# A prompt's expert slots in two halves: v rows in scan and attention, the second u rows in output projection and query

## The edit

The 128 slots of a prompt tile (q 0 and q 3) are handled as two parts of 64: u rows of part 0, v rows of part 0, u rows of part 1, v rows of part 1. A v fetch then brings 64 slots of two tokens instead of 128 slots of one, and `wcol` gets two columns per fetch with the other token's rows zero. The number and size of fetches stay, and so do the DVE and PE instructions for each. Each part has its own gelu, gate product, copy of h2 to `pv` and closing sum into x. The indices of part 0 are ready after half of the prompt's query heads. The sample tiles stay whole. SAMPLE_WEAVE is set anew: of 64 steps, 16 lie in norm, projection and the chunk stages (u, part 0), 16 in scan, Fourier mixer and attention (v, part 0), 16 in output projection and the first query points (u, part 1), and 16 in the rest of query and top-k (v, part 1). Before it was 32 of u, the last behind the Fourier mixer, and 32 of v.

```diff
+def parts_of(q):
+
+    return 2 if q in (0, 3) else 1
+
+
+def rows_of(q):
+    return SLOTS // parts_of(q)
+
+
+def steps_of(q):
+    return rows_of(q) // STEP
...
-    "norm1": ([1], 1), "proj": ([1, 1, 0, 1, 1, 0, 1, 0, 1, 0, 0, 1, 0, 1, 0, 1, 0, 1, 0], 1),
-    "intra0": ([1, 1, 0, 1, 1, 1, 1, 1, 1, 0], 0), "intra1": ([1, 1, 0, 1, 1, 1, 0, 1, 1, 0], 0),
-    "scan": ([1, 0, 0, 1, 0, 0, 1, 0], 0), "fnet": ([], 1), "attp": ([1, 1], 0), "att0": ([0, 2, 0], 0), "att1": ([0, 2, 0], 0), "out": ([0, 0, 0, 1, 0, 0, 1], 0),
-    "query": ([3] + [0, 1, 1, 1] * 2 + [1, 1, 1, 1] * 2, 1), "topk0": ([5], 0), "topk1": ([1], 0)}
+    "norm1": ([1], 1), "proj": ([1, 0, 1, 0, 1, 0, 1, 0, 0, 0, 1, 0, 1, 0, 0, 1, 0, 1, 0], 0),
+    "intra0": ([0, 1, 0, 1, 0, 1, 0, 0, 0, 0], 0), "intra1": ([0, 1, 0, 1, 0, 1, 0, 0, 0, 0], 0),
+    "scan": ([1, 1, 0, 1, 1, 1, 1, 1], 0), "fnet": ([], 1), "attp": ([1, 1], 0), "att0": ([0, 1, 1], 1),
+    "att1": ([0, 1, 1], 1), "out": ([1, 1, 1, 1, 1, 1, 1, 1], 0),
+    "query": ([3] + [1, 1, 2, 1, 0] + [1, 1, 1, 1] * 2 + [1, 1, 1], 1), "topk0": ([4], 0), "topk1": ([0], 0)}
...
-            for q, t in seq_tiles(u - 1):
-                own += [("u", q, t, i, i + 1, (h,)) for i in range(STEPS) for h in range(2)]
-            for q, t in seq_tiles(u - 1):
-                own += [("gelu", q, t)] + [("v", q, t, i, i + 1, (h,)) for i in range(STEPS) for h in range(2)] + [("end", u - 1, q, t)]
+            for part in range(parts_of(seq_tiles(u - 1)[0][0])):
+                for q, t in seq_tiles(u - 1):
+                    own += [("u", q, t, part, i, i + 1, (h,)) for i in range(steps_of(q)) for h in range(2)]
+                for q, t in seq_tiles(u - 1):
+                    own += [("gelu", q, t, part)] + [("v", q, t, part, i, i + 1, (h,)) for i in range(steps_of(q)) for h in range(2)]
+                    own += [("end", u - 1, q, t, part)]
...
-                if n < ahead or own[n][0] in ("gelu", "end", "modsum") and not isinstance(k, str):
+                if n < ahead or own[n][0] in ("gelu", "end", "modsum") and not isinstance(k, str) and k != ("query", 5):
...
-                                o = j * LANES + LANES - 1 - m
+                                o = j * LANES + LANES - 1 - m * parts_of(q)
                                 last = mm(pv[gr * LANES:gr * LANES + LANES, k, :], wcol[:, i % WCOLS, o:o + LANES],
-                                          ring[:, r % RING, k * 512:k * 512 + 512], start=m == 0, stop=m == LANES - 1)
+                                          ring[:, r % RING, k * 512:k * 512 + 512], start=m == 0, stop=m == lanes - 1)
...
+            def fill_wcol(q, c):
+
+                e = parts_of(q)
                 dst = wcol[:, c % WCOLS, LANES - 1:LANES - 1 + STEP * LANES].rearrange("p (m g x) -> p m g x", g=GROUPS, x=LANES)
-                src = wT[:, :].rearrange("p (g m) -> p m g", g=GROUPS)
-                fn(dst[:, :, :, 0], src[:, 2 * c:2 * c + 2, :]).then_inc(wcol_ready, 1)
-
-            def item_gelu(q, t):
-                nv = v_before["v", q]
-                act.wait_ge(*used(rows_before(phase_of["u", q]) + SLOTS - 1))
-                fn(dots[:, t, :], dots[:, t, :], ACT.Gelu).then_inc(*tick("gelu_done", q))
-                act.wait_ge(*done("wT_full", q))
-                fn(wT[:, :], pb[:, 2, 0:P]).then_inc(*tick("wT_copied", q))
-                act.wait_ge(*done("wT_copied", q))
-                if q:
-                    act.wait_ge(*used(rows_before(phase_of["v", q - 1]) + SLOTS - 1))
+                src = wT[:, :].rearrange("p (g m e) -> p m g e", g=GROUPS, e=e)
+                if e == 1:
+                    fn(dst[:, :, :, 0], src[:, 2 * c:2 * c + 2, :, 0]).then_inc(wcol_ready, 1)
+                else:
+                    fn(dst[:, :, :, 0:e], src[:, 2 * c:2 * c + 2, :, :]).then_inc(wcol_ready, 1)
...
-                    gap(u, "query", 4 * k + 4)
+                    gap(u, "query", 4 * k + 4 if k else 5)
...
+                    if k % 2 and nt == 1:
+                        dve.wait_ge(*stepped())
+                        q, t = seq_tiles(u)[0]
+                        dve.tensor_copy(idxu[:, t, slots_of(q, k // 2)], idxrow[:, k // 2, 0:64]).then_inc(*tick("idx_ready", (q, k // 2)))
+                        dve.tensor_copy(idxrow[:, k // 2, 64:128], idxrow[:, k // 2, 0:64]).then_inc(*(tick("idx_rows", u) if k == 3 else step()))
...
+                    dve.tensor_copy(pv[:, :, :], h2_of(t).rearrange("p (a b) -> p a b", a=2)).then_inc(*tick("u_operand", (q, part)))
+                    dve.wait_ge(*done("u_operand", (q, part)))
...
+                s = slots_of(q, part)
+                dve.wait_ge(*done("gelu_done", (q, part)))
+                if parts_of(q) == 2:
+                    tt(dots[:, t, slots_of(q, 1 - part)], dots[:, t, s], gatew[:, t, s], ALU.mult)
+                tt(dots[:, t, s], dots[:, t, s], gatew[:, t, s], ALU.mult).then_inc(*tick("w_ready", (q, part)))
```

More of the change, by code:

```diff
@@ L227, in schedule @@
     for q, t in seq_tiles(3):
-        main.append(("u", q, t, 0, STEPS, (0, 1)))
+        main.append(("u", q, t, 0, 0, STEPS, (0, 1)))
     main += [("xrows", 1), ("xrows", 2)]
     for q, t in seq_tiles(3):
-        main += [("gelu", q, t), ("v", q, t, 0, STEPS, (0, 1)), ("last", q, t)]
+        main += [("gelu", q, t, 0), ("v", q, t, 0, 0, STEPS, (0, 1)), ("last", q, t)]
     main.append(("final",))
@@ L276, in build @@
     for it in side + sched:
-        if it[0] in ("u", "v") and it[:2] not in phase_of:
-            v_before[it[:2]] = sum(k == "v" for k, _ in phase_of)
-            phase_of[it[:2]] = len(phase_of)
+        if it[0] in ("u", "v"):
+            key = (it[0], it[1], it[3])
+            if key not in phase_of:
+                v_before[key] = [(q, part) for kind, q, part in phase_of if kind == "v"]
+                phase_of[key] = sum(rows_of(q) for _, q, _ in phase_of)
     with ExitStack() as ctx:
@@ L453, in token, with rows_before, last_row, fills_before @@
             return s % GROUPS * LANES + s // GROUPS
-        def rows_before(phase):
-            return phase * SLOTS
+        def rows_before(kind, q, part):
+            return phase_of[kind, q, part]
+        def last_row(kind, q, part):
+            return phase_of[kind, q, part] + rows_of(q) - 1
+        def fills_before(q, part):
+            return sum(steps_of(x) for x, _ in v_before["v", q, part])
+        def slots_of(q, part):
+            return slice(rows_of(q) * part, rows_of(q) * part + rows_of(q))
         def landed(r):
@@ L546, in l_of, with item_rows @@
                 return 0 if q < 3 else 1
-            def item_rows(kind, q, t):
-                n = rows_before(phase_of[kind, q])
+            def item_rows(kind, q, part, t):
+                n = rows_before(kind, q, part)
                 if kind == "u":
-                    pool.wait_ge(*done("idx_ready", q))
+                    pool.wait_ge(*done("idx_ready", (q, part)))
                 else:
                     pool.wait_ge(*done("idxT_copied", q))
-                for s in range(SLOTS):
+                for s in range(rows_of(q)):
                     j = (n + s) % RING
@@ L565, in _ @@
                 pool.wait_ge(*done(*seen["last use of block", FIRST - 1]))
-            for kind, q in phase_of:
+            for kind, q, part in phase_of:
                 t = [t for u in range(4) for qq, t in seq_tiles(u) if qq == q][0]
-                item_rows(kind, q, t)
+                item_rows(kind, q, part, t)
         @block.tensor
@@ L1045, in st_query, with item_gelu, item_v @@
                         last.then_inc(*tick("h2_full", (u, i, k)))
-            def item_gelu(q, t):
[L1048 to L1053, removed]
+            def item_gelu(q, t, part):
+                pe.wait_ge(*done("w_ready", (q, part)))
+                take([2], ("wT_copied", (q, part)))
+                tr(pb[:, 2, 0:P], dots[:, t, :]).then_inc(*tick("wT_full", (q, part)))
+            def item_v(q, t, part, i0, i1, halves):
+                n, lanes = rows_before("v", q, part), LANES // parts_of(q)
                 if i0 == 0 and 0 in halves:
                     pe.wait_ge(*used(n - 1))
-                    if nv:
-                        pe.wait_ge(*done("v_summed" if q < 5 else "y_row", (q - 1, 1)))
+                    if v_before["v", q, part]:
+                        pe.wait_ge(*done("v_summed" if q < 5 else "y_row", (v_before["v", q, part][-1], 1)))
                     else:
@@ L1070, in item_v, with item_end @@
                                     pe.wait_ge(*landed(r))
-                                o = j * LANES + LANES - 1 - m
+                                o = j * LANES + LANES - 1 - m * parts_of(q)
                                 last = mm(pv[gr * LANES:gr * LANES + LANES, k, :], wcol[:, i % WCOLS, o:o + LANES],
-                                          ring[:, r % RING, k * 512:k * 512 + 512], start=m == 0, stop=m == LANES - 1)
```

(102 more changed lines are left out.)

20 lines of the change are left out of this document (9 added, 11 removed).

## The computation

```python
def peer(x, w_q, sub_keys, u_tab, v_tab):
    q = (xt @ w_q).astype(f32).reshape(t, PEER_HEADS, 2, PEER_QDIM // 2)
    s = jnp.einsum('thpc,hpkc->thpk', q, sub_keys.astype(f32))
    s_top, i_top = lax.top_k(s, PEER_TOPK)
    ...
    best, pos = lax.top_k(cand, PEER_TOPK)
    idx = jnp.take_along_axis(cand_idx, pos, axis=-1).reshape(t, PEER_HEADS * PEER_TOPK)
    gate = jax.nn.softmax(best, axis=-1).reshape(t, PEER_HEADS * PEER_TOPK)
    ...
        act = jax.nn.gelu(jnp.einsum('ted,td->te', jnp.take(u_tab, ib, axis=0), xb).astype(f32),
                          approximate=False)
        w = (gb * act).astype(x.dtype)
        return jnp.einsum('te,ted->td', w, jnp.take(v_tab, ib, axis=0))

def trunk_layer(x, mod, p, ssd_h0, gdn_h0, kv_ctx):
    h = rmsnorm(x, p['norm1_w']) * (1.0 + sc1) + sh1
    u = h @ p['w_in']
    ...
    y = jnp.concatenate([y_ssd, y_gdn, y_fn, y_att], axis=-1) @ p['w_out']
    x = x + g1 * y
    h2 = rmsnorm(x, p['norm2_w']) * (1.0 + sc2) + sh2
    x = x + g2 * peer(h2, p['peer_w_q'], p['peer_keys'], p['peer_u'], p['peer_v'])
```

## Where the time went without the edit

| | |
|---|---|
| median of three runs | 2624.39 us |
| profiled execution's own time | 2637.35 us |
| its span | 2635.6 us |
| PE busy | 1741.6 us (66%) |
| DVE busy | 1563.3 us (59%) |
| POOL busy | 1452.5 us (55%) |
| ACT busy | 372.9 us (14%) |
| moved by DMA | 959.35 MB, mean 364 GB/s |
| indirect fetches of u and of v rows | 768 and 768 |
| mean granted TensorE clock | 0.831 of full speed |

### One profiled run, no edit

One profiled execution on the slowest core, in us unless ns is written; L12 is line 12 of the kernel. 1 busy time (PEld: TensorE's weight loads), 2 busy tenths in 40 slices (PEclk: granted clock), 3 DMA queues, 4 the chain that ended last, 5 costly groups with the idle time before them and its releaser, 6 DMA issues.

```text
span 2635.6 us, 27950 instructions
## 1 busy us (share of the span) xinstructions
PE 1741.6 (66%) x10250; PEld 1070.4 (41%) x10250; DVE 1563.3 (59%) x4010; ACT 372.9 (14%) x917; POOL 1452.5 (55%) x1540
## 2 busy tenths in 40 slices
PE   6979598778984011079888699868991000088888
PEld 5858477746634011044244188746641000011111
DVE  2314899851689999931108279981499999900000
ACT  3322132121111000010111132211110000000000
POOL 0000455443566676757765645443567777777775
PEclk8989799878996555589999999978995555599999
DMA  9488599766999999999999989866999999999999
GB/s 395 160 326 319 219 421 345 259 227 235 405 410 420 420 420 420 420 361 412 403 415 420 388 330 375 286 226 231 376 411 381 420 420 420 420 420 419 412 420 371
DMA packets 249495, 959.35 MB, mean 364 GB/s; under 512 B 32400, under 2 KB 33680, under 8 KB 231568
## 3 DMA queue, kind: packets, MB, share of 16 engines
q0 software_dynamic: 221184, 805.40, 77.1%
q1 hardware_dynamic: 19584, 142.62, 13.6%
q10 hardware_dynamic: 8592, 9.56, 1.0%
HBM read 955.11 MB, written 2.36 MB: 363 GB/s over the span
## 4 chain that ended last, share of the span: by engine, by line
POOL 26%; PE 24%; DVE 23%; DMA 13%; issue 10%; ACT 2%; ACTq 0%; SPq 0%; POOLq 0%; DVEq 0%
POOL sb_ring L561 26%; PE pb L584 18%; DVE sb_ring L2001 10%; DMA sb_ring<-in_peer_v,sb_idxT 6%; DMA sb_ring<-in_peer_u,sb_idxu 5%; PE pv L584 5%; DMA sb_wring<-in_w_in_blocks 1%; PE pb L587 1%; DVE sb_i16u L1881 1%; DVE sb_big L1572 1%; ACT sb_big L1127 1%; DMA sb_ring<-in_w_mod_blocks 1%; DVE sb_xe L1877 1%; ACT sb_hT L1127 1%; DVE sb_big L1694 1%
## 5 line engine op out<-in xcount | busy, mean ns | idle before, releaser
L561 POOL DMA_INDIRECT sb_ring<-in_peer_u,sb_idxu x768 | 724.7, 944 | 698.7 <-DVE sb_idxT L1969 293.7
L561 POOL DMA_INDIRECT sb_ring<-in_peer_v,sb_idxT x768 | 727.6, 947 | 469.8 <-issue 210.2
L2001 DVE CUSTOM_DVE_ANT_0 sb_ring<-sb_ring,pv 128x1024 f32<-128x1024 f32 x768 | 907.7, 1218 | 29.9 <-DMA sb_ring<-in_peer_u,sb_idxu 22.9
L584 PE MATMUL pv<-sb_ring,sb_wcol 128*32 128x512 f32 x3072 | 645.7, 616 | 75.5 <-DMA sb_ring<-in_peer_v,sb_idxT 67.3
L584 PE MATMUL pb<-sb_hT,sb_wring 128*128 128x256 f32 (+1 forms) x1920 | 372.3, 354 | 49.8 <-ACT sb_big L1127 26.4
L584 PEld LDWEIGHTS pb<-sb_hT,sb_wring 128*128 128x128 f32 x1920 | 319.5, 201 | 122.8 <-issue 73.5
L584 PEld LDWEIGHTS pv<-sb_ring,sb_wcol 128*32 128x32 f32 x3072 | 125.1, 110 | 542.4 <-DMA sb_ring<-in_peer_v,sb_idxT 367.5
L587 PE MATMUL pb<-sb_cst,sb_dots 128*128 128x128 f32 x6 | 2.4, 402 | 409.6 <-DVE sb_dots L2007 409.6
L584 PE MATMUL pb<-sb_big 128*128 128x128 f32 (+1 forms) x1696 | 202.7, 281 | 17.7 <-DVE sb_big L1690 14.2
L584 PEld LDWEIGHTS pb<-sb_big 128*128 128x128 f32 (+1 forms) x1696 | 192.4, 192 | 32.5 <-DVE sb_big L1690 18.0
L2038 DVE TENSOR_TENSOR sb_big<-pv,sb_big 128x512 f32<-128x512 f32 x4 | 2.7, 687 | 318.0 <-PE pv L584 318.0
(11 more groups left out here) (240 smaller groups left out, 1690.0 us busy)
## 6 DMA issues: line engine op xcount, KB each, us to landing
sb_ring<-in_w_mod_blocks SPq DMA_DIRECT2D x38, 1024.0 KB, 7.0
sb_wring<-in_w_in_blocks SPq DMA_DIRECT2D x34, 1024.0 KB, 7.8
sb_wring<-in_w_q_blocks SPq DMA_DIRECT2D x26, 1024.0 KB, 8.0
sb_wring<-in_w_out_blocks SPq DMA_DIRECT2D x14, 1024.0 KB, 7.7
sb_ring<-in_peer_u,sb_idxu POOLq DMA_INDIRECT x768, 10.2
sb_ring<-in_peer_v,sb_idxT POOLq DMA_INDIRECT x768, 8.1
sb_wring<-in_w_mod_blocks SPq DMA_DIRECT2D x10, 1024.0 KB, 7.2
sb_ring<-in_w_in_blocks SPq DMA_DIRECT2D x6, 1024.0 KB, 14.3
```

The source lines that it names most:

```text
L561: pool.indirect_dma_start(ring[:, j, :], None, a["tab_" + kind][l_of(q)], bass.IndirectOffsetOnAxis(ap=of, axis=0)).then_inc(rows_in[j], 16)
L584: return nc.tensor.matmul(out, lhsT, rhs, start=start, stop=stop)
L2001: dve.tensor_tensor_reduce(out=row, in0=row, in1=pv[:, :, :].rearrange("p a b -> p (a b)"), scale=1.0, scalar=0.0, op0=ALU.mult, op1=ALU.a ...
```

## On the chip

Slower: a run takes 1.4% more time than it did.

The changed kernel takes 2661.67 us (median of 4 runs, 2658.47 to 2664.37) against 2625.46 us of the kernel before (4 runs, 2620.61 to 2627.42): a ratio of 1.014, 95% interval 1.0121 to 1.016. It is slower by about 36 us.

What follows compares the result with a forecast made beforehand. DVE and PE, both nearly full in the chunk work, were taken as the bound, not memory. A net 0 to 20 us gained per sample unit plus 6 us made about 26 us off 2624.4: 2598 us, range 2560 to 2636.

Steps and rivals of the forecast that it cites:

- The relief of the chunk stages: Projection and chunk stages of each sample unit: about 62 us less DVE work, of which 15 to 25 us shows as time.
- The cost of sixteen u steps between output projection and top-16: Output projection and start of query: 83 us of DVE over about 90 us, DVE idle before; about 5 us lost net.
- Scan and attention: In scan and attention, v steps replace u steps and more are added; PE has slack in the scan; 8 us allowed.
- The second gelu, operand copy and closing sum: A second set of these per prompt costs about 8 us in short dependent steps.
- the 645.7 us of the v rows: Cost of a v row on PE: 645.7 / 768 = 0.84 us, said to be with its waits.
- The earlier start of the gather in the first layer: The first layer's gather starts halfway through its top-k: some 6 us more gained.
- The other side: u rows delay query's top-16, second-half switches stall PE, chunk stages keep length: 20 us lost per sample unit, 2655 us; slower 0.23.

## Afterwards

### Why the prediction was wrong

In each sample unit (a mixing unit of the sample, with the prompt's expert rows woven into it) the prediction moved DVE's u rows out of projection and chunk stages and into the stretch from output projection to the query's first top-16, and expected a gain. The second sample unit took 481.6 us instead of 462.8 us. The main cause is that stretch: sixteen u steps, 64 rows, made it 98.0 us instead of 80.9 us.

**The relief of the chunk stages was put far too high.** The prediction took 62 us of DVE work (twelve steps of four u rows) out of projection and chunk stages in each sample unit and expected 15 to 25 us of it as time. The second sample unit gave 5.8 us, the first 10.2 us. In the second unit the first chunk stage fell from 40.7 to 35.7 us, and the second went from 57.6 to 58.5 us. A full DVE and a PE busy for 18 to 19 of 20 us had both been read, but only the DVE part could be taken away, and PE had waited for DVE in both chunk stages for only 7.8 us before (6.4 us after, 2.8 us of it for the gate product of the first half, which now lies there). With the u steps gone, the chain there is mostly matmuls (11.00 us for 96 of them, once in each of the four chunk stages), and DVE is idle for up to 14 of 20 us. Beside this the fetches nearly stopped (down to 42 GB/s); that this cost time later is likely, and not shown.

**The cost of sixteen u steps between output projection and top-16 was the step that failed most.** The prediction set 83 us of DVE against a stretch of about 90 us, called DVE idle before, and put the loss at 5 us net. The stretch was 80.9 us long before, and DVE was busy for 9.56 us of it. DVE's cost of a row was set too high (rows start 1.14 us apart, so 64 take 73 us), but DVE is busy for 85.74 us there, with what output projection, norm and top-16 need anyway, the new copy of h2 and the closing sum. Waits come on top. DVE's waits in the stretch, after (us in total, times, longest):

```profile
DVE sb_dots L2081 <- ACT sb_dots L1163: 6.2, 1, 6.2
DVE sb_xT L1927 <- PE pb L615: 3.2, 1, 3.2
DVE sb_ring L2073 <- DMA sb_ring<-in_peer_u,sb_idxu: 2.6, 3, 1.2
```

85.74 us busy and 12.0 us of these waits are 97.7 of 98.1 us. The first of the waits is for the second half's gelu, which now stands directly ahead of the top-16. The stretch became 17.1 us longer in this unit and 15.4 us in the other, and the top-k behind it, about 93 us of DVE work in order, moved with it, and so did the next gathers. This is the main cause of the measured loss. Two runs show it. With 128 KB fetches and 256-number sums for these rows, and everything else of the change in place, the stretch took 80.8 us and the kernel 1.0054 times the kernel before instead of 1.014. With full fetches and sums but only eight of the sixteen steps there, the stretch took 84.7 us; the kernel stayed slow (1.0169), as nine v steps had gone to the second chunk stage, where PE was full, and made it 17.4 us longer.

**The stretch is held by two things at once, which the prediction did not see.** 64 fetches of 512 KB are 33.6 MB, and at the 420 GB/s that this kernel reaches they take 80 us, with the weights of output projection and query beside them; DVE has its 86 us. Smaller fetches alone gave back 7.3 us of the stretch and shorter sums alone 2.6 us, neither seen in the timed ratio (1.0139 and 1.0151); both together gave 17.2 us. It would perhaps have been more, but with both changed, GpSimd (POOL), which issues the indirect fetches, held the stretch: 64 issues 1.25 us apart are 80 us. That it came out at the length of before is luck. The Trainium skill, page DMA: Bandwidth & Descriptors, section Where 436 GB/s comes from, puts the ceiling at the SBUF ports at 435 GB/s; the 413 GB/s over the whole stretch, and 417 to 422 GB/s in windows of about 10 us of it from 1831 us on, agree with a path that is full. The same section has a warning that for transfers between HBM and SBUF the HBM side binds, at about 358 GB/s; the measured rates from HBM, with one core at work, are above that, and the measurement decides. The Trainium skill, page VectorE: DVE Perf Modes, section on the TRN2 errata, counts 120 cycles and one per element at 0.96 GHz for an operation from PSUM to SBUF. For these sums, with one of two operands in PSUM, that gives an estimate of 1192 ns for 1024 numbers and 392 ns for 256; the traces have 1214 and 419 ns.

**Scan and attention were sized right.** Expected were 8 us for v steps in place of u steps; measured were 6.2 us in the second sample unit and 7.0 us in the first.

**The second gelu, operand copy and closing sum** were put at 8 us per prompt. Their price was not measured by itself. In the second unit DVE's wait for the gelu, 6.2 us, lies in the stretch ahead of the top-16 and is part of its 17.1 us. They are not what makes the change slow: with all of them kept and eight u steps in the stretch instead of sixteen, it took 84.7 us, 3.8 us more than before.

**The terms did not add up to the forecast.** A relief of 15 to 25 us, less 8 us for scan to attention, 5 us for the sixteen steps and 8 us for gelu, copy and sum, lies between 6 us lost and 4 us gained per sample unit, and not at 0 to 20 us gained. With two units and the 6 us for the earlier gather the terms give 2610 to 2630 us, not 2598 us. That slip is apart from the wrong sizes above: 2630 us is still 31 us short of what was measured. One reading was loose too and carries no term: the 645.7 us of the v rows are PE's busy time, and its 75.5 us of waits stand beside them.

**The earlier start of the gather in the first layer was put at 6 us and is not shown.** The first sample unit begins at 295.9 us after and 302.8 us before, but with whole slots and the new step counts it begins at 298.1 us, and in the other kernels with halves between 296.3 and 299.1 us.

**The other side was named, with a part of its mechanism.** That the u rows would hold back the top-16 and cost some 20 us per sample unit, for 2655 us, stood as the strongest way to a slower kernel. The u rows did hold it back, and a unit lost 18.9 us. But the gate product of the second half kept PE waiting for only 2.7 us in the stretch (that of the first, in the chunk stages, for 2.8 us), the chunk stages did not keep their length, and the fetches, the second thing that holds the stretch, were not named. So that the size came so near is in part luck.

### What to carry to other kernels

When filler work moves into a stage where its engine is idle, compare its whole demand, on every resource it uses, with the length that the stage has now, and look at what stands behind it in that engine's program: here 73 us of DVE and 80 us of DMA went into 81 us that were not empty, ahead of 93 us of top-k on the same engine. When two engines are both nearly full, taking one's load away gives only the time for which the other had waited for it (here 5.8 us for twelve steps of 4.6 us; in the chunk stages PE had waited 7.8 us). When two resources are tied, an experiment that relieves one shows little (7.3 and 2.6 us here, 17.2 us together); relieve both before either is ruled out, and ask of the result what holds the stretch then. Add up the terms of a forecast once more before it is given.

### What was not expected of the hardware

With 128 KB fetches and short sums DVE still waited 31.8 us for fetches in 80.7 us, with DMA at a share of 0.59. POOL issues them 1.25 us apart (0.95 us busy and 0.30 us between), without waiting for a buffer once, and its busy time per issue hardly depends on the bytes: 0.94 us for 512 KB in the changed kernel, 0.96 us for 128 KB. A fetch of 512 KB at 420 GB/s takes 1.25 us as well. So here the issuing is a third limit that stands level with the bytes. With full fetches, short sums and the weights beside them, POOL waited 11.3 us for buffers and DMA moved 414 GB/s at a share of 1.02, which points to the bytes as the limit there.
